# Encoder layer on one core: the prompt's attention bias gets four buffers and transfers of its own, and the first gather is issued ahead of VectorE's other one-hot tables

**Profile.** The page is one execution under the profiler, slowest core; times in us unless marked ns, Lnnn a source line. Parts: engine busy times, 40 slices in busy tenths (PEclk is TensorE's granted clock), DMA queues, the critical chain, the costliest instruction groups (busy, mean ns, idle before and its releaser), DMA issues.

```text
span 2249.9 us, 30606 instructions
## 1 busy us (share of the span) xinstructions
PE 2158.8 (96%) x11924; PEld 1878.6 (83%) x11924; DVE 1590.0 (71%) x1288; ACT 1379.6 (61%) x1118; POOL 183.4 (8%) x140
## 2 busy tenths in 40 slices
PE   6999979999995999999999999999999999999997
PEld 5867868888775998899988899898998989999896
DVE  5366334323437888888888888888888888888885
ACT  5365425222224777777777767777776777777774
POOL 2102200000013000010100101010010100101010
PEclk9999989999996999999999999999999999999999
DMA  5110142113415999999999999999999999999994
GB/s 228 58 54 26 38 137 73 61 70 113 162 57 202 358 376 361 375 371 374 367 374 372 369 375 372 368 376 362 381 369 366 383 352 382 367 374 371 366 379 173
DMA packets 71582, 623.99 MB, mean 277 GB/s; under 512 B 8336, under 2 KB 8720, under 8 KB 18800
## 3 DMA queue, kind: packets, MB, share of 16 engines
q1 hardware_dynamic: 63264, 595.62, 68.6%
q0 software_dynamic: 7840, 27.40, 4.3%
q10 hardware_dynamic: 432, 0.34, 0.0%
HBM read 609.70 MB, written 13.63 MB: 277 GB/s over the span
## 4 chain that ended last, share of the span: by engine, by line
PE 84%; DVE 5%; ACT 4%; issue 3%; DMA 3%; POOL 0%; SPq 0%; ACTq 0%; DVEq 0%; POOLq 0%
PE PS L492 26%; PE PS L494 26%; PE PS L493 26%; DVE x_w_low L1113 2%; ACT x_w_high L1046 2%; PE PS L573 2%; PE PS L832 1%; PE PS L588 1%; DMA bias_windows<-in_bias_prompt 1%; PE PS L501 1%; DMA w_raw<-in_w_in 1%; DVE hidden L1471 1%; PE PS L601 1%; ACT w_high L851 1%; PE PS L699 0%
## 5 line engine op out<-in xcount | busy, mean ns | idle before, releaser
L1113 DVE TENSOR_TENSOR x_w_low<-x_w_raw,x_w_high 128x2816 fp32r<-128x2816 f32 (+1 forms) x382 | 1176.7, 3090 | 243.7 <-ACT x_w_high L1046 242.3
L1046 ACT ACTIVATE x_w_high<-x_w_raw 128x2816 fp32r<-128x2816 f32 (+2 forms) x384 | 979.1, 2557 | 252.1 <-PE PS L494 207.0
L492 PE MATMUL PS<-x_w_high,xT_high 128*96 128x352 f32 x2048 | 667.4, 326 | 1.4 <-DVE xT_low L1113 1.4
L494 PE MATMUL PS<-x_w_high,xT_low 128*96 128x352 f32 x2048 | 660.2, 322 | 0.0
L493 PE MATMUL PS<-x_w_low,xT_high 128*96 128x352 f32 x2048 | 657.9, 321 | 0.0
L492 PEld LDWEIGHTS PS<-x_w_high,xT_high 128*96 128x96 f32 x2048 | 330.2, 161 | 6.8 <-issue 4.4
L493 PEld LDWEIGHTS PS<-x_w_low,xT_high 128*96 128x96 f32 x2048 | 332.5, 162 | 2.4
L494 PEld LDWEIGHTS PS<-x_w_high,xT_low 128*96 128x96 f32 x2048 | 331.7, 162 | 1.5
L492 PE MATMUL PS<-x_w_high,hidden_high 128*96 128x512 f32 x704 | 280.0, 398 | 2.3 <-DVE x_w_low L1113 1.0
L493 PE MATMUL PS<-x_w_low,hidden_high 128*96 128x512 f32 x704 | 278.2, 395 | 0.0
L494 PE MATMUL PS<-x_w_high,hidden_low 128*96 128x512 f32 x704 | 277.9, 395 | 0.0
(11 more groups left out here) (183 smaller groups left out, 1775.4 us busy)
## 6 DMA issues: line engine op xcount, KB each, us to landing
x_w_raw<-in_w_expert_gate SPq DMA_DIRECT2D x128, 1408.0 KB, 8.4
x_w_raw<-in_w_expert_up SPq DMA_DIRECT2D x128, 1408.0 KB, 8.9
x_w_raw<-in_w_expert_down SPq DMA_DIRECT2D x96, 1536.0 KB, 8.4
x_w_raw<-in_w_expert_down SPq DMA_DIRECT2D x32, 1024.0 KB, 7.0
w_raw<-in_w_in SPq DMA_DIRECT2D x20, 1024.0 KB, 4.8
x<-in_x_sample SPq DMA_DIRECT2D x8, 512.0 KB, 13.6
bias_windows<-in_bias_sample POOLq DMA_DIRECT2D x8, 512.0 KB, 3.9
w_raw<-in_w_out SPq DMA_DIRECT2D x4, 1024.0 KB, 5.0
```

The source lines that it names most:

```text
L492: mm(out, sh, mh, start=first, stop=False)
L494: return mm(out, sl, mh, start=False, stop=last)
L1046: a_(xh[:, w % SPLITS, 0:n], xraw[:, w % RAWS, 0:n], ACT.Copy).then_inc(x_high, 1)
L1113: return v.tensor_tensor(out, src, high.bitcast(F32), ALU.subtract)
```

**Old kernel.**

| what | value |
| --- | --- |
| time, median of 3 (lowest, highest) | 2252.39 us (2251.98, 2252.77) |
| profiled execution, its time; its span | 2251.67 us; 2249.9 us |
| mean granted TensorE clock, as a share of full speed | 0.983 |
| PE busy | 2158.8 us (96%) |
| DVE busy | 1590.0 us (71%) |
| ACT busy | 1379.6 us (61%) |
| POOL busy | 183.4 us (8%) |
| chain that ended last, by engine | PE 84%, DVE 5%, ACT 4%, issue 3%, DMA 3% |

**Task.**

```python
def token_mixer(x, ...):
    h = rms_norm(x, norm_g)
    proj = h @ w_in
    dq, dk, dv, nq, nk, nv, gates = jnp.split(proj, IN_SPLITS, axis=-1)
    ...
    o = diff_attention(q1, q2, k1, k2, dv, lam, rel_bias)
    y_diff = rms_norm(o, diff_subln) * (1.0 - lambda_init)
    ...
    # softmax(q k^T + bias of the offset inside a window of 8 x 16) @ v
    y_na = neighborhood_attention(nq, nk, nv, na_rpb).reshape(B, S, NA_WIDTH)
    g_diff, g_na = jnp.split(jax.nn.sigmoid(gates), 2, axis=-1)
    merged = g_diff * (y_diff @ w_br_diff) + g_na * (y_na @ w_br_na)
    return x + merged @ w_out

def expert_choice_ffn(h, w_router, w_gate, w_up, w_down):
    t = h.reshape(n, D)
    aff = jax.nn.softmax((t @ w_router).astype(jnp.float32), axis=-1)
    gate, idx = lax.top_k(aff.T, cap)          # cap = n / 8, for each group by itself
    def expert(args):
        wg, wu, wd, ix, g = args
        xe = t[ix]
        he = jax.nn.silu(xe @ wg) * (xe @ wu)
        return (he @ wd) * g[:, None].astype(he.dtype)
    ye = lax.map(expert, (w_gate, w_up, w_down, idx, gate))
    return jnp.zeros((n, D), h.dtype).at[idx.reshape(-1)].add(ye.reshape(-1, D)).reshape(B, S, D)
```

**Patch.** Three things are edited. The prompt's bias tables are laid out as four pairs of heads, each pair with a buffer and a semaphore of its own: pairs 0 and 1 are requested once VectorE has added the last bias of differential attention, pairs 2 and 3 once that attention's last output is copied; the sample's tables keep two buffers and wait only for the prompt pairs that lie under them. In the router, VectorE waits for a semaphore that GpSimd raises right behind the first gather before it makes the other 15 experts' one-hot tables, and TensorE transposes the gathered rows between the second and the third of the four products with those tables. The comparison with zero in the ranking becomes a tensor_tensor with a broadcast zero in place of a tensor_scalar.

```diff
+        bias_p = [at(f"bias_prompt{i}", off, 2 * PW) for i, off in enumerate((44992, 46016, 47040, 48320))]
...
+        zero = small[0:E, 169:170]
...
-        BIAS = [("diff", h, NT, bias_diff[h], bias[:, h % 2, :]) for h in range(4)]
-        BIAS += [("na", h, 2, bias_prompt[h], bias_w[:, h % 2, 0:PW]) for h in range(8)]
-        BIAS += [("na", h, 4, bias_sample[h], bias_w[:, h % 2, :]) for h in range(8)]
-
-        def bias_first(n):
-
-            return sum(b[2] for b in BIAS[:n] if b[0] == BIAS[n][0])
+        def bias_of(br, h, t0, qt):
+
+            if br == "diff":
+                return bias[:, h % 2, 384 - 128 * qt:]
+            if t0 == 0:
+                return bias_p[h // 2][:, PW * (h % 2) + 128 - 128 * qt:]
+            return bias_w[:, h % 2, NW * qt:]
...
-            def load_bias(nh):
-
-                b = nh % 2
-                if nh >= 2:
-                    pool.wait_ge(S(BIAS[nh - 2][0], "biased"), bias_first(nh - 2) + BIAS[nh - 2][2])
-                pool.dma_start(BIAS[nh][4], BIAS[nh][3]).then_inc(s_b[b], 16)
-
-            load_bias(0)
-            load_bias(1)
+            def load_diff(h):
+
+                if h >= 2:
+                    pool.wait_ge(S("diff", "biased"), NT * (h - 1))
+                pool.dma_start(bias[:, h % 2, :], bias_diff[h]).then_inc(s_b[h % 2], 16)
+
+            def load_prompt(i):
+
+                pool.dma_start(bias_p[i], bias_prompt[i]).then_inc(S("na", f"bias_prompt{i}"), 16)
+
+            def load_sample(h):
+
+                pool.wait_ge(S("na", "biased"), 4 * (h % 2) + 4 if h < 2 else 16 + 4 * (h - 1))
+                pool.dma_start(bias_w[:, h % 2, :], bias_sample[h]).then_inc(S("na", f"bias_sample{h % 2}"), 16)
+
+            load_diff(0)
+            load_diff(1)
...
             norm_rs("pd", 12, 8)
-            for nh in range(2, 6):
-                load_bias(nh)
+            load_diff(2)
+            load_diff(3)
+            pool.wait_ge(S("diff", "biased"), len(ATT["diff"]))
+            load_prompt(0)
+            load_prompt(1)
+            pool.wait_ge(S("diff", "out"), len(ATT["diff"]))
+            load_prompt(2)
+            load_prompt(3)
             norm_rs("yd", NT, 4)
             norm_rs("pn", 12, 8)
-            for nh in range(6, len(BIAS)):
-                load_bias(nh)
+            for h in range(8):
+                load_sample(h)
...
             gather(0)
+            nc.gpsimd.memset(small[:, 310:311], 0.0).then_inc(S("rt", "gather_issued"), 1)
...
-            for t in range(4):
+            def table_products(t):
                 pe.wait_ge(S("rt", "G"), t + 1)
...
+            table_products(0)
+            table_products(1)
             pe.wait_ge(S("rt", "tables"), 1)
             pe.wait_ge(S("x", "xe"), 16)
             for q in range(PRE):
                 transpose_tokens(q)
+            table_products(2)
+            table_products(3)
...
-                link(v.tensor_scalar(sel, out, 0.0, None, ALU.is_lt))
+                link(v.tensor_tensor(sel, out, zero.to_broadcast((E, w)), ALU.is_lt))
...
             v.tensor_copy(idxi[:, 0:2], idxf[:, 0:2]).then_inc(S("rt", "tables"), 1)
+            dve.wait_ge(S("rt", "gather_issued"), 1)
             for t in range(4):
                 one_hot(G[:, t], rk[:, t, :], CS).then_inc(S("rt", "G"), 1)
...
-    return out.reshape(8, P, PW)
+    return out.reshape(4, 2, P, PW).transpose(0, 2, 1, 3).reshape(4, P, 2 * PW)
```

More of the change, by code:

```diff
@@ L772, in _ @@
                            start=(t == 0 and e == 1), stop=t == 3, skip_group_check=True)
-            i.then_inc(S("rt", "slots"), 1)
+                if t == 3:
+                    i.then_inc(S("rt", "slots"), 1)
             def transpose_tokens(q):
@@ L1210, in attend @@
                         n = nt * P
-                        nh = h if br == "diff" else 4 + h if t0 == 0 else 12 + h
-                        if qt == 0 and (br == "na" or t0 == 0):
-                            dve.wait_ge(s_b[nh % 2], 16 * (nh // 2 + 1))
+                        if qt == 0 and t0 == 0:
+                            dve.wait_ge(*((s_b[h % 2], 16 * (h // 2 + 1)) if br == "diff" else
+                                          (S("na", f"bias_prompt{h // 2}"), 16)))
+                        elif qt == 0 and br == "na":
+                            dve.wait_ge(S("na", f"bias_sample{h % 2}"), 16 * (h // 2 + 1))
                         dve.wait_ge(S(br, "log"), a + 1)
@@ L1216, in attend @@
                             dve.wait_ge(S(br, "tr"), a - 3)
-                        c0 = {"diff": 384 - 128 * qt, "na": 128 - 128 * qt if t0 == 0 else NW * qt}[br]
+                        table = bias_of(br, h, t0, qt)[:, 0:n]
                         for m in range(nm):
@@ L1220, in attend @@
                                 out=maps[:, a % 4, m, 0:n], in0=PS[:, nm * (a % (4 // nm)) + m, 0:n],
-                                in1=BIAS[nh][4][:, c0:c0 + n],
+                                in1=table,
                                 scale=-1.0, scalar=3.0e38, op0=ALU.add, op1=ALU.min,
@@ L1321, in _ @@
             v.memset(one, 1.0)
+            v.memset(zero, 0.0)
             dve.wait_ge(S("rt", "g2"), 16)
```

**Outcome.** Change in run time: -0.19%.

| what | before | after |
| --- | --- | --- |
| median of 20 runs each (lowest, highest) | 2252.85 us (2248.71, 2257.31) | 2248.47 us (2244.43, 2251.34) |
| ratio, 95% interval | | 0.9981 (0.9974 to 0.9987) |
| profiled execution; its span | 2251.67 us; 2249.9 us | 2248.44 us; 2246.6 us |

The change made the kernel faster by 4.4 us. 15.7 us were forecast, and 2248.47 us lies above the range of 2232 to 2243 us.

What follows compares the result with a forecast made beforehand. Two stretches ahead of the experts' loop, on the chain that ended last, were taken to bound: neighbourhood attention's bias tables and the router. 14 + 1.6 + 0.6 - 0.5 = 15.7 us gave 2236.7 us, 2232 to 2243 in 8 of 10 cases.

Steps and rivals of the forecast that it cites:

- the prompt's tables bound the stage, and four buffers free it: Neighbourhood attention: the chain waits for the prompt's bias tables behind two shared buffers; having them early saves at most 15.5 us.
- The 1.5 us taken off for the start of the stage and the value windows: Neighbourhood attention: deducted from 15.5 us for the stage's start and the sample's value windows still being loaded, leaving 14.
- the 15.5 us: Neighbourhood attention: most that could go, 48 tiles taking 64.9 us where 47 steps of 1.05 us are 49.4.
- The strongest way to the other side: Windows and sample's tables come no sooner, TensorE waits there at lower clock, delays and held tables cost 1 us each: 2254 us.
- pieces of 6.10 and 8.72 us as waits: Neighbourhood attention: single waits the forecast read on the chain through the transfers of the prompt's bias tables.
- the 0.6 that were counted: Router: gather's issue falls from 4.43 to about 1 us; of those 3.4 only 0.6 counted, as tables start later.
- from 2.33 to 0.7 us by changing its form: Router: the comparison, beside a product of the same size at 0.68 us, should fall to about 0.7, giving 1.6 us.
- The 0.5 us for two more transfers ahead of GpSimd's first power: Between attention and its norm: two transfers issued there delay GpSimd's first power, on the chain, by perhaps 0.5 us.

**Why the forecast had the direction right and the size wrong.**

**Main cause.** The change made the kernel 4.4 us faster where 15.7 were forecast, because the stage of neighbourhood attention had two late inputs, one hidden behind the other: the prompt's bias tables, and the sample's value windows, blocks of the values that are written to DRAM and read back in eight loads of 256 KB. The change took the first away. TensorE then stood 9.0 us waiting for the windows and came out of the wait at half clock, which cost another 3.3 us: 12.3 us given back. Two runs show it: with the windows left out the changed kernel took 2236.51 us, and with the same windows loaded in 32 pieces of one grid row each it took 2236.14 us, both against 2248.47 as changed. The difference, 12.3 us, is the sum read from the trace; that it meets it so closely is partly luck, as 2236.14 is the median of four runs between 2232.99 and 2240.84.

**That the prompt's tables bound the stage, and four buffers free it: right.** The first sample tile comes 17.3 us after the first prompt tile, close to 16 steps of 1.05 us (16.8), and no tile waits for a bias table. The bias change alone, with the router as before, took 2249.05 us where the kernel before took 2252.68: 3.6 us (ratio 0.9983, 0.9974 to 0.9993).

**The 1.5 us taken off for the start of the stage and the value windows: this step failed.** From the 15.5 us that the stage took beyond its full pace the forecast took off 1.5 for its start and for the windows together. The start cost 0.5 us, but the windows cost 12.3, and in the traces the stage got 2.8 us shorter where 14 were forecast. The forecast saw that they were still being loaded and gave them a guess, without asking when they land and when they are needed. The page before had no wait for them, since the bias tables were later still; the transfers of the kernel before from 300 to 345 us did show that the queue was backed up:

```profile
w_raw<-in_w_branch_diff SPq DMA_DIRECT2D x1, 1024.0 KB, 19.3
```

This is a transfer put in the same queue right behind the windows, at 321.1 us. With the windows cut into rows it lands in 5.0 us. Its 19.3 us said that the windows could still be under way near 340 us. The kernel before first wanted them at 343.6 us; with the prompt's tiles at full pace they are wanted at 328 to 329.

**Why the windows are late.** In the changed kernel the eight loads run from 305.2 us to 338.1, 4.1 us each on average, while a store of the same 256 KB from all 128 partitions lands in 2.0 us. Each load's source is four grid rows of 32 columns. The transfers' view of the changed kernel, 290 to 345 us in 40 slices, gives the busy tenths of the 16 DMA engines and the store's time to landing:

```profile
DMA  0000505050502229722882222689999992222103
...
v_dram<-v SPq DMA_DIRECT2D x4, 256.0 KB, 2.0
```

While only windows move, the engines are at two tenths; the 7 to 9 are bias tables and branch weights beside them. Cut at the grid rows, so that each load's outermost dimension is 32, they are there in time. The Trainium skill, in "DMA: Bandwidth & Descriptors", section "Rules for kernel authors", says that an outermost dimension of c below 16 confines a transfer to at most c engines; with four rows that is 4 of 16, and the trace agrees as far as it goes, with its two tenths. No run here counts the engines one by one or cuts the loads smaller with four rows still outermost, so that the number of engines is the reason is argued and not shown. How much of the 33 us is due to the bytes of bias and branch weights that share the engines was not measured either.

**The strongest way to the other side.** The forecast's worst case was that the windows come no sooner than before and TensorE waits at the same place at its lower clock, with a time of 2254 us. The mechanism was the right one, but it was told as a case with almost no chance. Its sum was off too: the windows' first product came at 338.1 us in place of 343.6, so the prompt's tables saved more than the case allowed, and the kernel still ended 4.4 us faster.

**How large the bias waits were.** The 15.5 us by which the stage ran over its full pace were not the two buffers' alone. The forecast named pieces of 6.10 and 8.72 us as waits; they are the times from a table's issue to its landing, and VectorE's longest wait for a table was 5.6 us, of 16.2 in five waits for the prompt's tables. With only the windows cut into rows, and the two buffers kept, the kernel took 2244.75 us (ratio 0.9966, 0.9952 to 0.998): the prompt's tables landed in 3.4 us in place of 5.9. The slow windows kept the tables late, and the tables hid the slow windows. From the first to the last bias addition the stage took 64.9 us before, 62.1 with the change, 58.6 with the windows in rows alone and 49.7 with both, so 15.2 of the 15.5 us do go, but only when both inputs come in time. The times say the same: the windows' rows give 7.7 us alone and 12.3 behind the change, the change 4.4 alone and 8.6 behind the rows.

**The router: one term right, one wrong, the whole small.** The gather of the first expert's rows was held clear of VectorE's one-hot tables, and its issue fell from 4.43 to 1.03 us as forecast. Little of it counts, since the loop waits for the whole list, whose tables begin later: from the gather's issue to the first expert product it is 9.5 us where it was 10.7, so 1.2 us for the 0.6 that were counted. The comparison with zero in the ranking was to fall from 2.33 to 0.7 us by changing its form, and took 2.70. It ran beside a subtraction on GpSimd and ended only once that had ended: at 690.7 us for 690.1 in the changed kernel. The kernel before shows the same, its subtraction ending at 690.8 us and its comparison at 691.1:

```profile
678.54 12.24 POOL L445 TENSOR_TENSOR x_w_low<-x_w_raw,x_w_high 128x2816 fp32r<-128x2816 f32 x2
```

The product of 0.68 us that the forecast measured it by ran at 692.3 us, with that neighbour gone. With a quarter of GpSimd's two subtractions moved to VectorE, so that GpSimd was done before the comparison began, the comparison in its new form took 0.68 us. The neighbour was the cause, and the form no help: on the prompt's half-size table, where no subtraction runs beside it, the old form took 0.27 us and the new one 0.40.

```profile
L1359 DVE TENSOR_SCALAR selT_prompt<-work_prompt x1: 273/273/273, 642.0 to 642.0; 16x256 f32<-16x256 f32 x1
...
L1383 DVE TENSOR_TENSOR selT_prompt<-work_prompt,small x1: 404/404/404, 641.4 to 641.4; 16x256 f32<-16x256 f32 x1
```

From the first maxima to the gather's issue it is 20.2 us where it was 19.8, 0.4 us longer. So the stretch gained 0.8 us in the traces where 2.2 were forecast, and the router change alone measured 0.9998 (0.9989 to 1.0007). The Trainium skill, in "SBUF — State Buffer", section "Who interferes with whom", says that a VectorE instruction with two inputs from SBUF contends with a GpSimd instruction that reads SBUF; the 2.70 us beside the subtraction and the 0.68 us without it agree. The old form, which reads one table, was held as well (2.33 us).

**The 0.5 us for two more transfers ahead of GpSimd's first power: not there.** The power, GpSimd's part of the norm behind differential attention, starts at 206.68 us, where it was 206.77. The two issues fit between the last output's copy and the first sum of squares.

**What to carry to other kernels.**

Before forecasting what a removed wait gives, list every input that the freed work will want earlier, with the time at which it lands and the time at which it will be wanted; an input that arrives second-latest has no wait in the profile at all, and the only sign of it may be a later transfer on the same queue that takes far longer than it should (here 19.3 us, and 5.0 once the queue was free). A load whose source has a short outermost dimension (here four rows) is worth trying in pieces with a long one: the same bytes in four times as many transfers brought 12.3 us behind this change, and 7.7 without it. And before changing the form of a slow instruction, look at what runs beside it and whether both end together; an instruction to compare it with must have the same neighbours.

**What the runs showed of the hardware that had not been expected.**

TensorE's wait cost more than its length. Behind 9.0 us of idling it was granted 0.54 of its clock from 338 to 345 us, 3.3 us more; in the changed kernel without windows, with no such wait, the clock is at full speed from 324 to 357 us.

Another such stretch comes and goes with the execution. Near 595 us, where TensorE waits for the output weights to land and be split, the granted clock (the third number from the end) from 590 to 602 us was, in the kernel before, the changed kernel, and the router change alone:

```profile
590.00:602.00 12.00, 9.85 (x44) 7.80 (x43) 4.12 (x6) 1.92 (x1) 0.00 (x0) 1.00 0.98 410
...
590.00:602.00 12.00, 9.10 (x34) 6.99 (x33) 3.71 (x6) 1.92 (x1) 0.00 (x0) 0.86 0.85 359
...
590.00:602.00 12.00, 9.67 (x38) 7.56 (x37) 3.71 (x6) 1.92 (x1) 0.00 (x0) 0.89 1.00 421
```

TensorE's wait there was 2.2, 2.9 and 2.3 us in these three. The bias change alone (a wait of 2.9 us) and the kernel before with its windows in rows (3.0) show 0.86 as well, and the changed kernel with less of GpSimd's subtraction (1.2) shows 1.00. The drop is there with the bias tables as before and missing with the new ones, so it isn't the change's doing; the wait follows how long the output weights take to land, 5.5 to 7.3 us in these six.

The changed kernel's profiled execution lost 2.2 us there that the bias stage had won (2.9 us ahead at the stage's end, 0.75 us at the router): 0.7 because the weights landed in 7.13 us in place of 6.41, and 1.5 behind the wait. The experts' loop, which the change doesn't touch, took 1541.0 to 1542.7 us from its first product to the end in the eight profiled executions. A difference of 2 us between two single profiles of this kernel is therefore no finding; the medians of many runs are.
